# A tenth 2 MB weight slot for the expert stream of a hybrid decoder step

## The edit

A tenth slot, `spare`, of 128 x 4096 float32 (16 KB in each partition) is allocated. Its room comes from Pool's DMA scratch, which is set to 2048 bytes, and from small tables: the int32 iota goes, and `N0`, `N1T` and `NSTo` share one tile. `PLACES` gets ten entries. Unit 4 (first half of expert 1's gate matrix) goes to the new slot and is issued in head 5 of the mLSTM loop; units 5 to 9 are issued at the signals of the former units 4 to 8. Pool's small loads for the router and the experts count on another semaphore and are issued after a wait for the first two loads.

```diff
-PLACES = [3, 4, 5, 6, 0, 1, 2, 7, 8]
+PLACES = [3, 4, 5, 6, 8, 0, 1, 2, 7, 9]
...
+        spare = sb("spare", [P, SLOT])
-        iota_i = sb("iota_i", [P, P], I32)
-        N0 = sb("N0", [64, P])
-        N1T = sb("N1T", [64, P])
-        NSTo = sb("NSTo", [HA, P])
+        NR = sb("NR", [P, P])
+        N0 = NR[0:64, :]
+        N1T = NR[0:64, :]
+        NSTo = NR[64:64 + HA, :]
...
-        slot = [ring[:, i * SLOT:(i + 1) * SLOT] for i in range(6)] + [arena[:, a:a + SLOT] for a in (EARLY, LATE)]
+        slot = [ring[:, i * SLOT:(i + 1) * SLOT] for i in range(6)] + [arena[:, a:a + SLOT] for a in (EARLY, LATE)] + [spare[:, :]]
...
             mixer_unit(1)
-            sp.wait_ge(s.late_in, 16 * 13)
+            sp.wait_ge(s.late_in, 16 * 7)
             mixer_unit(U_QKV)
...
                 if h == 3:
                     mixer_unit(U_Z)
+                if h == 5:
+                    fill(gate_v, 1, 4)
...
-                half_matrix(up_v, 1, up_no(1) + 1, r)
...
-            first_unit(gate_v, 1, 4, s.wo_unit, 2)
-            first_unit(gate_v, 1, 5, s.wo_unit, 3)
-            first_unit(down_v, 0, 6, s.mo_ps, KD)
+            first_unit(gate_v, 1, 5, s.wo_unit, 2)
+            first_unit(down_v, 0, 6, s.wo_unit, 3)
             first_unit(down_v, 0, 7, s.mo_ps, KD)
             first_unit(up_v, 1, 8, s.mo_ps, KD)
+            first_unit(up_v, 1, 9, s.mo_ps, KD)
...
-            g.iota(iota_i[:], pattern=[[1, P]], base=0, channel_multiplier=0)
+            g.iota(iota[:], pattern=[[1, P]], base=0, channel_multiplier=0, allow_small_or_imprecise_dtypes=True)
-            g.tensor_copy(iota[:], iota_i[:])
...
+            pool.wait_ge(s.prev_in, 32)
-            pool.dma_start(wr[:, :, 0:4], w_r1[0].rearrange("(k p) g -> p k g", p=P)).then_inc(s.late_in, 16)
+            pool.dma_start(wr[:, :, 0:4], w_r1[0].rearrange("(k p) g -> p k g", p=P)).then_inc(s.prev_in, 16)
...
-            dve.wait_ge(s.late_in, 16 * 13)
+            dve.wait_ge(s.late_in, 16 * 7)
...
-    nc = _bacc.Bacc("TRN2", target_bir_lowering=False, num_devices=1)
+    nc = _bacc.Bacc("TRN2", target_bir_lowering=False, num_devices=1, dynamic_dma_scratch_size=2048)
```

More of the change, by code:

```diff
@@ L399, in program @@
         vb_in = [sem(f"vb_in{i}") for i in range(2)]
-        arrived = unit_in + bb_in + [st_in[2]]
+        arrived = unit_in + bb_in + [x_in[0], st_in[2]]
         st_out = [sem(f"st_out{i}") for i in range(3)]
@@ L419, in unit_at @@
             return UNIT_SLOT[u], sum(48 if n == U_QKV else 16 for n in same)
-        mix_in = [0] * 6 + [64, 64, 16 * len(range(2, HA + NB, 3))]
+        mix_in = [0] * 6 + [64, 64, 16, 16 * len(range(2, HA + NB, 3))]
         for u in range(N_MIX):
@@ L593, in v_rows, with fill @@
                 sp.dma_start(VB[h % 2], v_dram[h:h + 1, :].to_broadcast([P, NB * DH])).then_inc(vb_in[h % 2], 16)
+            gate_v, up_v, down_v = (t[0].rearrange("e (u p k) n -> e u p (k n)", u=2, p=P) for t in (w_gate, w_up, w_down))
+            def fill(w, x, n):
+                i = PLACES[n % NS]
+                if i < len(slot):
+                    sp.dma_start(slot[i], w[x, n % 2]).then_inc(arrived[i], 16)
+                else:
+                    for b in range(2):
+                        sp.dma_start(PIECES[b], w[x, n % 2][:, b * SLOT // 2:(b + 1) * SLOT // 2]).then_inc(arrived[i], 16)
             def state_step(n):
@@ L646, in _ @@
             mixer_unit(U_OUT + 2)
-            gate_v, up_v, down_v = (t[0].rearrange("e (u p k) n -> e u p (k n)", u=2, p=P) for t in (w_gate, w_up, w_down))
             def taken(n, r):
@@ L667, in taken @@
                     sp.wait_ge(s.gu_ps, r * NX + (n + 3) // 6)
[L669 to L676, removed]
             def half_matrix(w, x, n, r):
@@ L687, in first_units @@
                     taken([u for u in range(6 * NX) if u % NS == n][-1], r - 1)
-                    w = (gate_v, gate_v, up_v, up_v, gate_v, gate_v, down_v, down_v, up_v)[n]
-                    fill(w, 1 if n in (4, 5, 8) else 0, n)
+                    w = (gate_v, gate_v, up_v, up_v, gate_v, gate_v, down_v, down_v, up_v, up_v)[n]
+                    fill(w, 1 if n in (4, 5, 8, 9) else 0, n)
             def expert_stream(r):
-                half_matrix(up_v, 1, up_no(1) + 1, r)
                 for x in range(2, NX):
@@ L811, in _ @@
             pool.dma_start(N0[:, :], n0[0].rearrange("b h d -> (b h) d")).then_inc(s.late_in, 16)
-            pool.dma_start(wr[:, :, 0:4], w_r1[0].rearrange("(k p) g -> p k g", p=P)).then_inc(s.late_in, 16)
-            pool.dma_start(wr[:, :, 4:20], w_r2[0].rearrange("(k p) g e -> p k (g e)", p=P)).then_inc(s.late_in, 16)
-            pool.dma_start(br[:, 0:4], b_r1.to_broadcast([P, 4])).then_inc(s.late_in, 16)
-            pool.dma_start(br[:, 4:20], b_r2.rearrange("o g e -> o (g e)").to_broadcast([P, 16])).then_inc(s.late_in, 16)
+            pool.wait_ge(s.prev_in, 32)
+            pool.dma_start(wr[:, :, 0:4], w_r1[0].rearrange("(k p) g -> p k g", p=P)).then_inc(s.prev_in, 16)
+            pool.dma_start(wr[:, :, 4:20], w_r2[0].rearrange("(k p) g e -> p k (g e)", p=P)).then_inc(s.prev_in, 16)
+            pool.dma_start(br[:, 0:4], b_r1.to_broadcast([P, 4])).then_inc(s.prev_in, 16)
+            pool.dma_start(br[:, 4:20], b_r2.rearrange("o g e -> o (g e)").to_broadcast([P, 16])).then_inc(s.prev_in, 16)
             for half in range(2):
                 pool.dma_start(gain4[:, 4 * half:4 * half + 4],
-                               norm_ffn[0, 512 * half:512 * (half + 1)].rearrange("(p k) -> p k", p=P)).then_inc(s.late_in, 16)
+                               norm_ffn[0, 512 * half:512 * (half + 1)].rearrange("(p k) -> p k", p=P)).then_inc(s.prev_in, 16)
             pool.dma_start(s_ca[0, :, 0:2, :], conv_a0[0, :, 1:3, :]).then_inc(s.out_conv, 16)
@@ L1155, in _ @@
                 token_copy(b)
-            act.wait_ge(s.late_in, 16 * 13)
+            act.wait_ge(s.prev_in, 16 * 8)
             loaded = {}
@@ L1484, in _ @@
                 if h == 2:
+                    dve.wait_ge(s.prev_in, 16 * 8)
                     v.tensor_tensor(wr[:], wr[:], bc_last(PV[:, V_NFF:V_NFF + KD], 20), ALU.mult)
@@ L1911, in _ @@
                               ident[0:HB, 2 * c + j:2 * c + j + 1].to_broadcast([HB, HD]), RX[:, :], start=True, stop=True)
-            pe.wait_ge(s.late_in, 16 * 13)
+            pe.wait_ge(s.late_in, 16 * 7)
             tr(bank[5][:, 272:336], N0[:, :], ident[0:64, 0:64]).then_inc(s.bcm_ps, 1)
```

## What the kernel has to compute

```python
u = hn @ p['w_in']                       # mixer: 1024 -> 4640 columns
... # conv, q/k/v, mLSTM of 8 heads; conv, SSD scan of 16 heads, both with carried states
out = concatenate([h_a, y], -1) @ p['w_out']
h = h + out
...
gate = gp * softmax(top2)                # top-1 of 4 groups, top-2 of its 4 experts
hg = einsum('sd,edf->sef', xr, p['w_gate'])   # 16 experts of 1024 x 1024
hu = einsum('sd,edf->sef', xr, p['w_up'])
y  = einsum('sef,efd->sd', silu(hg) * hu * gr[..., None], p['w_down'])
h = h + y;  return rmsnorm(h, norm_final)
```

## The kernel as it stood

| what | value |
|---|---|
| device time, median of 3 runs | 805.92 us (805.38 to 806.31) |
| profiled execution, its own time | 806.23 us |
| its span | 804.4 us |
| its mean granted TensorE clock | 0.991 |
| TensorE busy | 768.3 us (96%) |
| VectorE / ScalarE / Pool busy | 288.9 / 216.4 / 28.7 us |
| moved by DMA | 263.69 MB, mean 328 GB/s |
| share of the chain of waits | PE 73%, DMA 15%, DVE 7%, ACT 3% |

### Its profile

One profiled execution on the slowest core, in us unless ns is written; L12 is line 12 of the kernel. 1 busy time (PEld: TensorE's weight loads), 2 busy tenths in 40 slices (PEclk: granted clock), 3 DMA queues, 4 the chain that ended last, 5 costly groups with the idle time before them and its releaser, 6 DMA issues.

```text
span 804.4 us, 9663 instructions
## 1 busy us (share of the span) xinstructions
PE 768.3 (96%) x3789; PEld 399.5 (50%) x3789; DVE 288.9 (36%) x722; ACT 216.4 (27%) x612; POOL 28.7 (4%) x85
## 2 busy tenths in 40 slices
PE   6998999998999999999999999999999998998995
PEld 5886777776667788633333333333333332233232
DVE  4944545678988320331130031121210201202204
ACT  4237666738654100430101101101011001001013
POOL 7000000001000100000000000000000000000000
PEclk9999999999999999999999999999999999999998
DMA  9953556584886749469999999999999999999992
GB/s 245 323 185 97 194 155 216 167 277 136 256 276 196 303 196 425 173 265 430 426 428 424 429 427 424 429 427 429 424 428 427 428 422 432 426 426 429 425 402 84
DMA packets 76541, 263.69 MB, mean 328 GB/s; under 512 B 7447, under 2 KB 46619, under 8 KB 62905
## 3 DMA queue, kind: packets, MB, share of 16 engines
q1 hardware_dynamic: 74704, 259.02, 82.3%
q0 software_dynamic: 1568, 3.91, 1.4%
q10 hardware_dynamic: 216, 0.07, 0.1%
HBM read 251.15 MB, written 11.99 MB: 327 GB/s over the span
## 4 chain that ended last, share of the span: by engine, by line
PE 73%; DMA 15%; DVE 7%; ACT 3%; issue 1%; ACTq 0%; POOL 0%; DVEq 0%; POOLq 0%
PE bank L2299 21%; PE bank L1870 10%; PE bank L2378 9%; PE bank L2149 7%; DMA arena<-in_w_down 5%; DMA arena<-in_w_up 5%; DMA ring<-in_w_up 4%; PE bank L1858 4%; PE bank L2324 4%; PE bank L2258 3%; PE bank L1963 2%; DVE h_tok L1407 2%; PE bank L2312 1%; PE bank L2268 1%; PE bank L2025 1%
## 5 line engine op out<-in xcount | busy, mean ns | idle before, releaser
L2299 PE MATMUL bank<-ring,arena 128*64 128x512 f32 x704 | 159.2, 596 | 5.3 <-DMA ring<-in_w_up 3.7
L1870 PE MATMUL bank<-arena,ring 128*128 128x264 f32 (+1 forms) x448 | 109.1, 397 | 4.3 <-DVE arena L1548 2.1
L2299 PEld LDWEIGHTS bank<-ring,arena 128*64 128x64 f32 x704 | 47.9, 137 | 102.3 <-issue 91.0
L1870 PEld LDWEIGHTS bank<-arena,ring 128*128 128x128 f32 x448 | 83.0, 190 | 23.7 <-issue 5.5
L508 DVE COPY arena<-bank 64x512 f32<-64x512 f32 x15 | 10.2, 683 | 205.5 <-PE bank L2378 205.5
L2378 PE MATMUL bank<-ring,arena 128*64 128x512 f32 x304 | 68.2, 593 | 3.0 <-DMA ring<-in_w_down 3.0
L1735 DVE TENSOR_TENSOR arena<-bank,WG 128x512 f32<-128x512 f32 x16 | 16.9, 1056 | 130.0 <-PE bank L2299 130.0
L2149 PE MATMUL bank<-arena,ring 128*128 128x264 f32 x256 | 58.7, 388 | 0.0
L2299 PE MATMUL bank<-arena 128*64 128x512 f32 x240 | 55.6, 598 | 2.0 <-DMA arena<-in_w_up 1.2
L2149 PEld LDWEIGHTS bank<-arena,ring 128*128 128x128 f32 x256 | 48.1, 190 | 9.3 <-issue 1.4
L1201 ACT ACTIVATE arena<-bank 128x512 f32<-128x512 f32 x15 | 9.0, 597 | 148.0 <-PE bank L2312 148.0
(11 more groups left out here) (384 smaller groups left out, 830.2 us busy)
## 6 DMA issues: line engine op xcount, KB each, us to landing
ring<-in_w_gate SPq DMA_DIRECT2D x22, 2048.0 KB, 25.1
ring<-in_w_up SPq DMA_DIRECT2D x22, 2048.0 KB, 28.7
ring<-in_w_down SPq DMA_DIRECT2D x19, 2048.0 KB, 27.4
arena<-in_w_down SPq DMA_DIRECT2D x11, 2048.0 KB, 30.8
ring<-in_w_in SPq DMA_DIRECT2D x9, 2048.0 KB, 11.5
arena<-in_w_up SPq DMA_DIRECT2D x5, 2048.0 KB, 25.5
arena<-in_w_gate SPq DMA_DIRECT2D x5, 2048.0 KB, 31.1
out<-h_tok SPq DMA_DIRECT2D x16, 512.0 KB, 5.3
```

The source lines that it names most:

```text
L1870: last = mm(b[:, q0:T], slot_k(UNIT_SLOT[u], 512)[:, k, o:o + P], hT[:, k, q0:T], start=(k == 0), stop=(k == KD - 1))
L2299: last = mm(b[CAP * half:CAP * (half + 1), :], XG[:, k, (e % 2) * CAP:(e % 2 + 1) * CAP], w(kk)[:, half * 512:(half + 1) * 512], start=(k ...
```

## On the chip

New time over old: 0.9932, so faster.

The kernel after takes 800.76 us (median of four runs, 800.34 to 801.38) against 805.65 us for the kernel before in the same comparison: the ratio is 0.9932, with a 95% interval of 0.9908 to 0.9956. That is 4.9 us less.

The account below looks back on a forecast made before the run. The prediction took the expert stage's weight transfers to set the end, with TensorE setting its own pace before 594 us. One unit fewer in the busy stretch gave 805.9 - 4.9 = 801.0 us, range 799.6 to 803.6.

Parts of the forecast that it names:

- The price of a unit, 4.9 us: Expert stage: weights set the end at 426 GB/s, so a 2 MB unit (2.097 MB) costs 4.9 us of transfer.
- TensorE has enough waiting to give up: Expert stage after 594 us: TensorE's waits for units total 8.5 us, so all 4.9 us of the gain shows.
- The unit moved fits the mixer: Mixer, head 5: DMA share 0.71, TensorE busy 59 of 60 us; 4.9 us of transfer fit behind the queued state load.
- The stream is fed on the same schedule: Saturated stream: same start, one unit further on; slots wait for the unit ten back, so last unit lands 4.9 us earlier.
- The small parts within 0.5 us: Opening and Pool: fewer small loads before q/k/v weights, int iota dropped, router loads awaited later; effect within 0.5 us.
- The other side, near 808 us: Mixer: unit ahead of head 6's loads, or Pool's stalled loads, costs about 7 us; slower by over 0.2% given 0.05.

## Review

### Why the prediction was right

The main cause of the measured 4.9 us is that ten units of weights instead of nine are in SBUF when the stream begins to run without a gap. From there to the end the kernel after takes 444.6 us and the kernel before 449.7 us. With the tenth slot present but loaded only once that stream ran, the gain was gone (804.46 us against 805.28 us, ratio 0.9998, interval 0.9984 to 1.0012). A unit is half of one expert weight matrix; the stream is the run of these transfers to the end of the kernel, and it begins at about 354 us, when TensorE has taken the first unit and SyncE may fill its slot again.

- *The price of a unit, 4.9 us.* Right. It was the 2.097 MB of a unit divided by the 426 GB/s of a late window. Where TensorE of the kernel after waits for each unit, its blocks of 16 matmuls start 4.89 us apart (737.04 and 741.93 us). The Trainium skill's "HBM Reference", section "Specifications (TRN2)", says that a core streaming alone measures about 425 GB/s; this case's traces agree, with 426 to 429 GB/s before and after.
- *TensorE has enough waiting to give up.* Right. Its waits for weights were put at 8.5 us by the list of waits, and 4.8 us were left afterwards. The list is a lower bound: a group of 12 matmuls that comes once every two experts went from 0.68 us ahead of the kernel before (at 578 us) to 5.75 us ahead (at 746 us), so by 5.1 us, while the list shortened by 3.7 us. The prediction placed the waits after 594 us. At 594 us the chain of work that ended last passes into a transfer, which releases TensorE at 630 us after a stall too short to be listed; the first listed wait is at 678 us. The sum doesn't hang on that.
- *The unit moved fits the mixer.* Right. The prediction put the tenth unit's transfer into the mixer, where the DMA share was 0.71. With 2.1 MB more in 120 to 180 us TensorE stayed busy 59.00 us there, and a matmul at 269.63 us moved to 269.76 us, 0.13 us later. But the mixer was not needed for it: with the unit issued at 332 us, at the end of the output projection, the kernel took 800.09 us. The prediction had worked out that the queue stands still from 348 us to the first freed slot at 354 us, and the traces show it (nothing moves from 350 to 354 us). It used that hole only to show that the stream starts at the same time; the hole also has room for a unit. It is still open in the kernel after, so an eleventh unit issued at 332 us should fit it; no run tested that.
- *The stream is fed on the same schedule.* Right. The DMA share is 1.00 to 1.01 and the rate 426 to 429 GB/s in every window from 360 to 750 us, before and after. With the kernel before cut to eight slots it is 427 to 428 GB/s from 400 to 750 us too, and the time grew by 5.1 us, about the price of one unit.
- *The small parts within 0.5 us.* The small parts are the smaller scratch, the joined tables and the parted loads of Pool. Not contradicted: with them alone the kernel took 805.02 us against 805.28 us, ratio 0.9995; but the interval of 0.9983 to 1.0008 goes from 1.4 us less to 0.6 us more, so 0.5 us wasn't resolved. The q/k/v weights were issued 4.7 us earlier (14.74 instead of 19.47 us), and the next unit of the input projection still went out at 36.08 us, where it had gone at 35.82 us. So starting that load earlier brought nothing forward.
- *The other side, near 808 us.* The fear was that the moved unit or Pool's stalled loads would hold the mixer up. It didn't come. The value rows of head 7 came 1.1 us later (issue at 155.93 us instead of 154.81 us), and the mixer took that up. Pool did stand still for 6.19 us at the opening, without a loss that the times show.

The DMA share of the late window was given as 1.00 in the prediction where the row shows 1.01.

### What to carry to other kernels

Where a stream of transfers runs without a gap to the end of the kernel, ask of one more slot whether it lets the stream start further on. Here a tenth slot was worth 4.9 us when its unit had landed before the gapless part began, and nothing that could be measured when it hadn't. So count the units that have landed when the queue fills up for good, and price each at its transfer time, up to the waiting that the consumer has to give up. Look first for the last hole of the queue before that point: here a unit issued at 332 us, in time for the hole at 350 us, was as good as one issued at 144 us. To measure such a change, take the length from the first freed slot to the end of the span: over the kernels with equally many units landed it repeated within 0.2 us, while the spans of those with nine differed by 2.9 us.

### What the runs showed of the hardware

TensorE's granted clock varies between executions at the same place of the same code, and what this costs is larger than the difference between some of the kernels. One such place is the router. There TensorE runs filler matmuls, whose results nobody uses, and four of them follow a wait of 0.9 us for VectorE. In the kernel before they took 3.11 us together, with a granted clock of 0.91 over 335 to 354 us; in the kernel after it was 1.00 and they took 1.98 us:

```profile
341.63 1.98 PE L2240 MATMUL bank<-arena,ident 128*128 128x512 f32 x4
```

A filler matmul took up to 1061 ns in the kernel before against a median of 592 ns, and from 341.5 to 344.5 us its granted clock was 0.62 against 1.00 in the kernel after, so the clock was for a part of this stretch at the lower of its two levels (1.2 instead of 2.4 GHz). It isn't the change: with the small parts alone the four matmuls took 3.20 us, with the tenth slot filled only after the first freed slot 1.98 us, and the medians of these two kernels (805.02 and 804.46 us) are closer together than that. In the kernel with eight slots they took 1.98 us too. It accounts for most of what the profiled pair shows beyond the median: the first slot was freed 0.68 us earlier although the mixer ran 0.13 us later. The remaining 5.1 us of the pair is 0.2 us over the price of a unit; that was not settled. The opening is another such place: the granted clock of the first 60 us is 0.94 before and after, and 0.97 with the small parts alone and with the tenth slot filled after the first freed slot.

Pool waited 6.19 us between two loads of the router's weights with the scratch of 2048 bytes. Of the kernel after:

```profile
11.04 0.94 POOL L815 DMA_DIRECT2D wr<-in_w_r  x1 [1.15 <-DMA ring<-in_state_ssm_conv]
18.16 0.90 POOL L816 DMA_DIRECT2D wr<-in_w_r  x1 [6.19 <-issue]
```

Before, these two followed each other at 10.01 and 11.01 us. With the small parts alone, without a tenth slot, the wait is 6.10 us; with eight slots and the scratch left as it was, the two loads follow each other at 10.09 and 11.02 us. The profile names no releaser, and the small parts also changed what Pool waits for ahead of the first of these loads, so that it waited for room in its scratch is an inference and wasn't tested by itself. The Trainium skill's "SBUF — State Buffer", section "SBUF size: 192, 224, or 256?", calls 16 KiB of each partition the carveout for the descriptor rings of Pool's transfers. By that figure, as an estimate, setting the scratch to 2048 bytes freed 14 KiB, most of the 16 KiB of a slot; the runs show that the slot found room. The 7 us by which the second load starts later were not seen in the time.
